# Closing a chain of accumulations bank by bank, and two norms from one set of sums

### Which function is being tuned?

```python
def rmsnorm(x, g):
    y = xf * lax.rsqrt(jnp.mean(xf * xf, axis=-1, keepdims=True) + EPS) * g
def first_block(...):
        x = x + peer_ffn(h2, ...)           # sum over experts of gate * activation * v
    return rmsnorm(x, g_final)
def hybrid_layer(x, ...):
    h = rms_norm(x, norm1_g)
    z = h @ w_in
    ...
    # gated unit of the layer: second norm, then x + (silu(h @ w_gt) * (h @ w_up)) @ w_ffn_out
def second_block(x, ...):
    for l in range(2):
        x = hybrid_layer(x, ...)
    return x
```

### What does the change do?

The last three units of `peer_v` and of `ffn_out` run bank by bank: all three units into the first bank, then into the second, and so on. At the first block's end X is added up per bank and multiplied by the final gain into a new tile XG; ACT squares both X and XG, and from the four sums comes one root that holds both norms. The turns of the first layer read XG, and X is made of XG afterwards. The fillers of the final norm go. In both layers ACT and DVE prepare the layer's second and third units at other places in their programs.

```diff
 KF = D_FF // P
 KEEP_WARM = 8
+CLOSING = 3
 SKEW = 384
...
         self.hidden = self.pair("hidden", [P, KF, TOKENS], at=overlay)
         at = self.addr(self.gates2)
+        self.XG = self.place("X_gained", [P, TILES, D], at=at + 8192)
         self.sumT = self.pair("sumT", [P, KD, TOKENS], at=at)
...
         self.bias_rows = self.place("bias_rows", [P, SKEW], at=at + 8 * SKEW + 32)
-STATS = {n: i + 1 for i, n in enumerate(("nm", "nx", "nf", "nl", "n1.0", "n2.0", "n1.1", "n2.1"))}
+STATS = {n: i + 1 for i, n in enumerate(("nm", "nx", "nf", "n1.0", "n2.0", "n1.1", "n2.1"))}
 TURNS = {n: 4 * i for i, n in enumerate(("nm", "nx", "nf", "n1.0", "n2.0", "n1.1", "n2.1"))}
...
         last.then_inc(unit_mm, 1)
         at.unit = n + 1
+    def close_banks(key, units, lhs_of, ready_of, banks):
+
+        last_units = range(units - CLOSING, units)
+        ends = [(t, h) for t in range(TILES) for h in range(2)]
+        for t, h in ends:
+            for i in last_units:
+                n = U[key, i]
+                if (t, h) == ends[0]:
+                    pe.wait_ge(*k.lo_ready[n])
+                    pe.wait_ge(*ready_of(i))
+                s, cols = n % SPLIT_SLOTS, slice(h * 512, (h + 1) * 512)
+                last = mm3(banks[t][h][:, :], lhs_of(i).at(lambda x: x[:, t * P:(t + 1) * P]),
+                           Pair(k.unit_hi[s][:, cols], k.unit_lo[s][:, cols]), False, i == units - 1)
+                if (t, h) == ends[-1]:
+                    last.then_inc(unit_mm, 1)
+                    k.mm_done[key, i, t, h] = (unit_mm, n + 1)
+                elif i == units - 1:
+                    last.then_inc(tm_mm, 1)
+                    tm_count[0] += 1
+                    k.mm_done[key, i, t, h] = (tm_mm, tm_count[0])
+        at.unit = U[key, units - 1] + 1
+
     def keep_warm(name):
...
             bank = take(SIDE + k2, (name, k2))
             if k2 == 0 and scaled:
-                pe.wait_ge(k.sem("norm_diag"), STATS[name] - (STATS[name] > STATS["nl"]))
+                pe.wait_ge(k.sem("norm_diag"), STATS[name])
             for j in range(2):
...
     def token_rows(name):
         bank = take(SIDE + 4, (name, "rows"))
-        pe.wait_ge(k.sem("norm_diag"), STATS[name] - (STATS[name] > STATS["nl"]))
+        pe.wait_ge(k.sem("norm_diag"), STATS[name])
         for t in range(TILES):
...
         banks = [[take(SIDE + 2 * t + h, ("peer_v", t, h)) for h in range(2)] for t in range(TILES)]
         pe.wait_ge(k.sem("unit_gated"), units_gated(KEYS - 1))
-        for j in range(KEYS):
+        for j in range(KEYS - CLOSING):
             ep = k.epair[j % 3]
             pe.wait_ge(k.sem("expert_lo"), j + 1)
             one = ep.at(lambda x: x[:, :].unsqueeze(1))
-            tm_unit("peer_v", j, one, 0, 1, 1024, banks, j == 0, j == KEYS - 1)
-        keep_warm("nl")
+            tm_unit("peer_v", j, one, 0, 1, 1024, banks, j == 0, False)
+        close_banks("peer_v", KEYS, lambda j: k.epair[j % 3], lambda j: (k.sem("expert_lo"), j + 1), banks)
     def layer(l):
         name = lambda s: f"{s}.{l}"
         keep_warm(name("n1"))
-        for _ in norm_turns(k.X, name("n1")):
+        for _ in norm_turns(k.XG if l == 0 else k.X, name("n1")):
             pass
...
         del rotation[3:]
         banks = [[take(SIDE + 2 * t + h, (name("ffn_out"), t, h)) for h in range(2)] for t in range(TILES)]
-        for i in range(KF):
-            tm_unit(name("ffn_out"), i, k.hidden, i, 1, 1024, banks, i == 0, i == KF - 1,
-                    lambda c: (k.sem("hidden_lo"), KF * l + c + 1))
+        done = lambda c: (k.sem("hidden_lo"), KF * l + c + 1)
+        for i in range(KF - CLOSING):
+            tm_unit(name("ffn_out"), i, k.hidden, i, 1, 1024, banks, i == 0, False, done)
+        close_banks(name("ffn_out"), KF, lambda i: k.hidden.at(lambda x: x[:, i, :]), done, banks)
     mixer()
...
             if j + 2 < KEYS:
                 expert_hi(j + 2)
-            advance("peer_v", j)
-        norm_stats("nl", k.X, [((t, h), k.over["peer_v", t, h]) for t in range(TILES) for h in range(2)], k.squares2)
+            if j <= KEYS - CLOSING:
+                advance("peer_v", j)
+
+    def both_norm_stats(name):
+
+        sq, pieces = k.small("nl_sq", 4 * TILES), [(h, t) for t in range(TILES) for h in range(2)]
+        activation(k.small(name + "_t", 1), k.ones[:, 0:1], ACT.Sqrt)
+        for i, (h, t) in enumerate(pieces):
+            cols = slice(h * 512, (h + 1) * 512)
+            act.wait_ge(*k.over["peer_v", t, h])
+            activation(k.squares2[:, t, cols], k.X[:, t, cols], ACT.Square, accum_out=sq[:, h * TILES + t:h * TILES + t + 1])
+            act.wait_ge(k.sem("x_gained"), i + 1)
+            a = (2 + h) * TILES + t
+            last = activation(k.squares3[:, t, cols], k.XG[:, t, cols], ACT.Square, accum_out=sq[:, a:a + 1])
+        last.then_inc(k.sem("norm_squares"), 1)
+        roots = k.small("nl_r", 2 * TILES)
+        act.wait_ge(k.sem("norm_sums"), STATS[name])
+        activation(roots, roots, ACT.Sqrt, scale=1.0 / D).then_inc(k.sem("norm_roots"), 1)
     def layer(l):
         name = lambda s: f"{s}.{l}"
-        pieces = [(t, h) for t in range(TILES) for h in range(2)]
         if l == 0:
-            ready = [(th, (k.sem("x_final"), i + 1)) for i, th in enumerate(pieces)]
+            both_norm_stats(name("n1"))
+            key, units = "peer_v", KEYS
         else:
-            ready = [((t, h), k.over[f"ffn_out.{l - 1}", t, h]) for t, h in pieces]
-        norm_stats(name("n1"), k.X, ready, k.squares4)
+            key, units = f"ffn_out.{l - 1}", KF
+            norm_stats(name("n1"), k.X, [((t, h), k.over[key, t, h]) for t in range(TILES) for h in range(2)], k.squares4)
+        advance(key, units - 2)
         for _ in norm_hi(name("n1"), name("norm1"), k.hT2):
             pass
+        advance(key, units - 1)
         def bias_tables():
...
             act.wait_ge(k.sem("ffn_product"), KF * l + i + 1)
             split_hi(k.hidden.hi[:, i, :], k.t2[:, i % 2, :], "hidden_hi")
-        for i in range(KF):
+        for i in range(KF - CLOSING + 1):
             advance(name("ffn_out"), i)
...
         own.then(V.reciprocal(r, r))
         return r
+    def both_norm_sums(name):
+
+        sq, roots = k.small("nl_sq", 4 * TILES), k.small("nl_r", 2 * TILES)
+        one, both = roots[:, 0:TILES], roots[:, TILES:]
+        col = lambda i: sq[:, i * TILES:(i + 1) * TILES]
+        dve.wait_ge(k.sem("norm_squares"), STATS[name])
+        own.then(V.scalar_tensor_tensor(one, col(0), EPS * D, col(1), ALU.add, ALU.add))
+        own.then(V.scalar_tensor_tensor(both, one, EPS, col(2), ALU.mult, ALU.add))
+        V.tensor_tensor(both, both, col(3), ALU.add).then_inc(k.sem("norm_sums"), 1)
+        dve.wait_ge(k.sem("norm_roots"), STATS[name])
+        own.then(V.reciprocal(roots, roots))
+        return both
+
     def norm_diag(name):
-        r = norm_sums(name)
+        r = both_norm_sums(name) if name == "n1.0" else norm_sums(name)
         if name == "nx":
...
         gate_unit(KEYS - 1)
         expert_lo(1)
-        for j in range(KEYS - 1):
+        for j in range(KEYS - CLOSING + 1):
             if j + 2 < KEYS:
                 expert_lo(j + 2)
             advance("peer_v", j)
         dve.wait_ge(k.sem("landed_x_back"), 16 * 2 * TILES)
-        add_wide("peer_v", KEYS - 1)
-        r = norm_sums("nl")
         dve.wait_ge(k.sem("landed_g_final"), 16)
         for t in range(TILES):
             for h in range(2):
                 cols = slice(h * 512, (h + 1) * 512)
-                V.scalar_tensor_tensor(k.X[:, t, cols], k.X[:, t, cols], r[:, t:t + 1], k.g_final[:, cols], ALU.mult,
-                                       ALU.mult).then_inc(k.sem("x_final"), 1)
+                dve.wait_ge(*k.mm_done["peer_v", KEYS - 1, t, h])
+                V.tensor_tensor(k.X[:, t, cols], k.bank[SIDE + 2 * t + h][:, :], k.X[:, t, cols], ALU.add).then_inc(
+                    k.free[SIDE + 2 * t + h], 1)
+                dve.wait_ge(*k.over["peer_v", t, h])
+                V.tensor_tensor(k.XG[:, t, cols], k.X[:, t, cols], k.g_final[:, cols], ALU.mult).then_inc(
+                    k.sem("x_gained"), 1)
     def layer(l):
         name = lambda s: f"{s}.{l}"
+        key, units = ("peer_v", KEYS) if l == 0 else (f"ffn_out.{l - 1}", KF)
         norm_diag(name("n1"))
-        if l == 0:
-            advance("peer_v", KEYS - 1)
-        else:
-            advance(f"ffn_out.{l - 1}", KF - 1)
+        advance(key, units - 2)
         for _ in norm_lo(name("n1"), name("norm1"), k.hT2):
             pass
+        advance(key, units - 1)
+        if l == 0:
+            r = k.small("nl_r", 2 * TILES)
+            dve.wait_ge(k.sem("norm_squares"), STATS[name("n1")])
+            for t in range(TILES):
+                V.tensor_scalar(k.X[:, t, :], k.XG[:, t, :], r[:, t:t + 1], None, ALU.mult)
         V.memset(k.cu[:, :, 0:TAPS2 - 1], 0.0)
...
             advance(*up)
```

(5 more changed lines are left out.)

### What does the profiler show before the change?

One profiled execution on the slowest core, in us unless ns is written; L12 is line 12 of the kernel. 1 busy time (PEld: TensorE's weight loads), 2 busy tenths in 40 slices (PEclk: granted clock), 3 DMA queues, 4 the chain that ended last, 5 costly groups with the idle time before them and its releaser, 6 DMA issues.

```text
span 2168.2 us, 38679 instructions
## 1 busy us (share of the span) xinstructions
PE 2133.6 (98%) x15116; PEld 2002.0 (92%) x15116; DVE 1350.5 (62%) x2654; ACT 1226.9 (57%) x2186; POOL 974.2 (45%) x791
## 2 busy tenths in 40 slices
PE   8999999999999999999999999999999999999999
PEld 7998989999999998888889899999998999899997
DVE  4456555999666756666665765356654854546664
ACT  6668554556777765555555556645445465655443
POOL 5776547998666740000005775550002876561000
PEclk9999999999999999999999999999999999999999
DMA  6543565666444456666665554465665545455665
GB/s 230 155 132 122 168 192 166 196 184 180 143 145 141 144 185 194 194 194 194 193 193 170 180 163 144 137 179 171 186 195 172 174 146 163 138 158 174 186 191 159
DMA packets 103672, 370.16 MB, mean 171 GB/s; under 512 B 11450, under 2 KB 12866, under 8 KB 102980
## 3 DMA queue, kind: packets, MB, share of 16 engines
q1 hardware_dynamic: 103492, 367.69, 55.6%
HBM read 365.53 MB, written 2.11 MB: 170 GB/s over the span
## 4 chain that ended last, share of the span: by engine, by line
PE 87%; DVE 6%; ACT 4%; issue 1%; POOL 1%; DMA 1%; SPq 0%; ACTq 0%; DVEq 0%; POOLq 0%
PE stream_bank L560 16%; PE stream_bank L562 16%; PE stream_bank L561 16%; PE side_bank L560 11%; PE side_bank L562 11%; PE side_bank L561 11%; PE side_bank L869 1%; PE side_bank L868 1%; ACT unit_hi L1130 1%; PE side_bank L638 1%; DVE swa_var L2352 1%; PE side_bank L676 1%; POOL unit_lo L2489 1%; PE side_bank L696 1%; ACT squares L1157 1%
## 5 line engine op out<-in xcount | busy, mean ns | idle before, releaser
L2489 POOL TENSOR_TENSOR unit_lo<-raw,unit_hi 128x512 fp32r<-128x512 f32 (+1 forms) x724 | 934.6, 1318 | 392.9 <-ACT unit_hi L1130 390.8
L1130 ACT ACTIVATE unit_hi<-raw 128x1024 fp32r<-128x1024 f32 (+1 forms) x678 | 708.8, 1046 | 215.1 <-PE side_bank L562 73.3
L1691 DVE TENSOR_TENSOR unit_lo<-raw,unit_hi 128x1024 fp32r<-128x1024 f32 (+1 forms) x316 | 390.0, 1235 | 204.0 <-ACT unit_hi L1130 203.3
L560 PE MATMUL stream_bank<-hT_hi,unit_hi 128*128 128x256 f32 x1360 | 398.6, 293 | 2.9 <-POOL unit_lo L2489 2.9
L562 PE MATMUL stream_bank<-hT_hi,unit_lo 128*128 128x256 f32 x1360 | 384.5, 283 | 0.0
L561 PE MATMUL stream_bank<-hT_lo,unit_hi 128*128 128x256 f32 x1360 | 384.4, 283 | 0.0
L560 PE MATMUL stream_bank<-h2T_hi,unit_hi 128*128 128x256 f32 x1024 | 293.3, 286 | 0.0
L562 PE MATMUL stream_bank<-h2T_hi,unit_lo 128*128 128x256 f32 x1024 | 289.8, 283 | 0.0
L561 PE MATMUL stream_bank<-h2T_lo,unit_hi 128*128 128x256 f32 x1024 | 289.6, 283 | 0.0
L560 PEld LDWEIGHTS stream_bank<-hT_hi,unit_hi 128*128 128x128 f32 x1360 | 260.0, 191 | 10.0 <-issue 5.3
L2564 POOL TENSOR_TENSOR gmlp_ws<-gmlp_ws,layer_consts 128x128 f32<-128x128 f32 x8 | 3.5, 462 | 583.0 <-DMA gmlp_ws<-in_gmlp_ws_dram 583.0
(11 more groups left out here) (369 smaller groups left out, 4698.0 us busy)
## 6 DMA issues: line engine op xcount, KB each, us to landing
raw<-in_peer_u_dram SPq DMA_DIRECT2D x128, 512.0 KB, 3.6
raw<-in_peer_v_dram SPq DMA_DIRECT2D x128, 512.0 KB, 4.2
raw<-in_gate_dram SPq DMA_DIRECT2D x64, 512.0 KB, 3.6
raw<-in_gt_dram SPq DMA_DIRECT2D x44, 512.0 KB, 4.3
raw<-in_up_dram SPq DMA_DIRECT2D x44, 512.0 KB, 4.3
raw<-in_ffn_out_dram SPq DMA_DIRECT2D x44, 512.0 KB, 4.1
raw<-in_branch_dram SPq DMA_DIRECT2D x32, 512.0 KB, 3.6
raw<-in_w_gate_dram SPq DMA_DIRECT2D x24, 512.0 KB, 3.6
```

The source lines that it names most:

```text
L560: mm(out, l.hi, r.hi, start=start, stop=False)
L1130: activation(k.unit_hi[n % SPLIT_SLOTS][:, 0:w], k.raw[n % RAW_SLOTS][:, 0:w], ACT.Copy).then_inc(k.sem("unit_hi"), 1)
L1691: V.tensor_tensor(k.unit_lo[s][:, 0:w], k.raw[n % RAW_SLOTS][:, 0:w], k.unit_hi[s][:, 0:w], ALU.subtract).then_inc(unit_lo, 1)
L2489: last = G.tensor_tensor(k.unit_lo[s][:, cols], k.raw[n % RAW_SLOTS][:, cols], k.unit_hi[s][:, cols], ALU.subtract)
```

### How long did it take before?

| what | value |
|---|---|
| time, median of 3 runs | 2172.87 us (2171.93 to 2174.74) |
| the profiled execution's span | 2168.2 us |
| PE busy | 2133.6 us, 98% |
| DVE busy | 1350.5 us, 62% |
| ACT busy | 1226.9 us, 57% |
| POOL busy | 974.2 us, 45% |
| granted PE clock, every stretch read | 1.00 |
| a layer's stream products | 24 for a unit, 0.12 us apart |
| products of `peer_v` and `ffn_out` | 12 for a unit, 0.227 us apart |
| from the last add's end (2166.05) to the end of the span | 2.1 us |

### Faster or slower?

The kernel needs nearly the same time, 0.36% more.

The changed kernel took 2182.07 us (median of 5 runs, 2180.47 to 2187.07) beside 2174.74 us for the kernel before on the same chip (median of 5, 2171.93 to 2176.57): 7.3 us slower, ratio 1.0036 with a 95% interval of 1.0024 to 1.0047. The profiled execution has a span of 2180.5 us and took 2181.92 us.

What follows compares the result with a forecast made beforehand. PE was taken to be busy 98% of the span, so only its gaps could be won. Terms +2.0 + 3.2 - 0.2 = +5.0 us, plus 0.7 for the clock, gave 2178.6 us, range 2175.5 to 2183.

Steps and rivals of the forecast that it cites:

- The main cause: Both layers: third unit's split behind the norm's lower halves delays load queue, gating weights, POOL's split and PE's fourth unit.
- The turns come 3.9 us earlier in the first layer: Ahead of the first layer: 16 fillers and one root dropped, turns at about 1147.7 instead of 1151.63; gain becomes idle time.
- the terms listed for it: First layer, last product to turns: add and product 0.69 each, square 0.6, five steps about 0.2 each, diagonals 0.48 us.
- 2.0 us of loss: First layer: third unit's split ends at about 1154.6, 2.0 us later than before, and PE's fourth unit with it.
- The second layer wins next to nothing ahead of the turns: Ahead of the second layer: 16 fillers run until 1661.34 whatever the norm does, so the turns win 0.2 us.
- A new wait of 3.2 us in the second layer: Second layer's fourth unit: POOL's first split moves to about 1676.8, PE wants it at 1673.6; 3.2 us lost.
- The end: End of the kernel: the last add and its store stay; 0.2 us taken off.
- 0.7 us for a lower granted clock: First layer: after some 7 us idle in one piece, PE may restart at a lower granted clock; 0.7 us added.
- The strongest way to the other side: First layer: gating weights land in 3.5 us instead of 6.5, second wait half as long, about 2173; no separate chance given.

### Why was the prediction right, and which term was too small?

A few words first. A unit is 128 rows of weights, and its split is the subtraction that makes its lower half; the turns are PE's products that turn X into features by tokens, with which a layer's work on PE begins.

The main cause is the one forecast. The change put the split of a layer's third unit behind the norm's lower halves; the load queue waits for that split ahead of the sixth load and holds the gating weights behind it; POOL masks those weights before it splits the fourth unit; PE waits for that. The kernel went from 2174.74 to 2182.07 us, and with the weights fetched one load earlier, all else of the change kept, it took 2169.39 us. So 12.7 us hung on that one order in the queue: the 7.3 us lost, and a gain of 5.4 us that it had hidden. With the late split on DVE alone, put into the kernel before, the time was 2185.07 us.

- **The turns come 3.9 us earlier in the first layer, and PE gets nothing of it: right.** They moved from 7.84 to 3.90 us after the last product, and the fourth unit from 21.47 to 22.00. The 3.9 is met exactly, but the terms listed for it (0.69 + 0.69 + 0.6 + 5 x 0.2 + 0.48) add up to 3.5 only, so 0.4 of it stands without a source. For the fourth unit 2.0 us of loss were forecast; it was 0.5. The split did end 2.0 us later (8.83 to 10.81), but from its end to PE's fourth unit were 11.2 us instead of 12.6: the issue of the layer's constants took 0.43 us instead of 1.28, and the weights landed in 6.02 instead of 6.53. The forecast took the rest of the chain for fixed, and it was not.
- **The second layer wins next to nothing ahead of the turns, because the fillers run on: right.** 0.4 us, forecast 0.2.
- **A new wait of 3.2 us in the second layer: right.** PE sat idle for 2.97 us there, and its fourth unit began 2.7 us later.
- **The end: 0.2 us forecast to be won, 0.04 measured.**
- **0.7 us for a lower granted clock, in the first layer: the term that was mis-sized.** The forecast gave no working for the 0.7. The clock fell from 1.00 to 0.50 in both waits, not in the longer one alone, and 14 and 27 steps between products took 0.21 us instead of 0.12: 1.3 + 2.6 = 3.9 us. With fillers in the two waits, and PE's fourth units at the same places, the clock stayed at 1.00 and the kernel took 2177.39 us, 4.7 less. The prediction looked for a danger in the long idle only; the short one cost twice as much, because there the clock fell 0.6 us before PE started again, and in the long one 3.5 us before.
- **The strongest way to the other side, weights that land in 3.5 us: did not come.** They landed in 6.02 us. The two layers differ in a point that the forecast did not weigh: in the first, the layer's constants, 960 KB, are fetched between the unit's load and the weights, and in the second nothing is, and there they took 3.7 us. No run moves the constants alone, so that they make the difference is likely and not shown.

The sum was too small by 1.6 us (5.7 forecast, 7.3 measured): the waits came out lower than forecast, 0.5 + 2.7 instead of 2.0 + 3.2, and the clock 3.2 us higher. The two errors have opposite signs, so that the total came this close is in part luck.

The Trainium skill, page "TensorE: Matmul & The Clock Gate", section "Part 1: The HAM clock gate (the "warmup" mystery)", describes two granted rates, half and full, and says that idleness brings the lower one. This trace agrees: 0.50 and 1.00 are the levels behind and ahead of the two waits. The same page of the Trainium skill puts what warming up costs at under 1% of a typical kernel's span; here it is 3.9 of 2182 us, 0.18%, but more than half of what was measured for this change.

One forecast made after the result went wrong. Putting the third unit's preparation back ahead of the norm was expected to win 11.6 us and won 5.7 (2176.39 us). The split then ended 4.4 us earlier, but two loads of 512 KB went out shortly ahead of the weights instead of one, and they landed after 7.67 us; PE still waited 2.9 us in the first layer and the clock still fell. The better cure was the order in the load queue, not the order on DVE. The Trainium skill, page "DMA: Bandwidth & Descriptors", section "Queues, rings and completion order", says that descriptors of one ring are consumed in ring order on each DMA engine. The 7.67 against 6.02 us fit that, and so do 5.5 against 3.7 in the second layer. With one load ahead, though, the first layer's fetch also varied, from 6.02 to 7.03 us over the profiled kernels; and no run here separates waiting behind the loads from sharing bandwidth with them.

### What carries over to other kernels?

Before moving a small operation behind a norm, follow who waits for it through queues that issue in order: here one late subtraction on DVE held back a load, and a fetch that had nothing to do with it stood behind that load. Where a norm gets faster, look at once for the next thing PE needs, since 3.9 us won ahead of the turns became idle three units later. And count an idle of PE twice, once for its length and once for the products that run slowly behind it; where it can't be removed, fillers inside it keep the clock up (4.7 us here), while shortening it in part can leave the clock's cost as it was or raise it: with the first layer's idle cut from 5.66 to 2.9 us there, the slow steps behind it rose from 14 to 27.

### What did the runs show of the hardware that was not expected?

The number of slow products is not in proportion to the idle ahead of them. Behind 1.2 us of waiting (kernel before) the clock stayed at 1.00; behind 5.66 us in the first layer of the changed kernel 14 steps were slow; behind 2.97 us in its second layer, and behind 2.9 us in the first with the third unit's preparation put back ahead of the norm's halves, 27 were. With the late split alone in the kernel before, 5.88 us were followed by 15 and 3.76 us by 22. What counts in these traces is how long before PE's restart the clock fell, 3.5 us in the first layer of the changed kernel and 0.6 in the second.

The clock also falls in places that no edit touched, and in some executions only. PE in 20 us of the mixer and 20 us of the first layer's attention: the kernel before, then the changed kernel for the first stretch and the kernel with fillers in its waits for the second:

```profile
220.00:240.00 20.00, 16.54 (x130) 1.00 0.39 110
1360.00:1380.00 20.00, 20.00 (x147) 1.00 0.40 129
```

```profile
220.00:240.00 20.00, 16.55 (x117) 0.91 0.33 106
1360.00:1380.00 20.00, 20.00 (x134) 0.91 0.43 133
```

A clock of 0.91 over 20 us is at most 20 x 0.09 = 1.8 us. The profile of the changed kernel had such stretches at 20, 60 and 220 us, ahead of all that the change touches, and that of the kernel before had none. The same products of the two traces lie 0.47 us apart at 29.5 us of the kernel before, 2.05 at 44, 3.64 at 114 and 5.15 at 289, and 5.14 at the last product of the first block. So the 5.1 us by which the changed kernel's execution reached that point later are three steps of 1.5 to 1.6 us, one across each slow stretch, and 0.5 us from the first 30 us, where PE waited for other loads.

The same goes for the timed runs. The 28 runs of the kernel before lie between 2169.18 and 2179.86 us, and the time follows the mean granted clock on record for each: the two runs at 1.000 took 2169.18 and 2170.64 us, the five at 0.996 took 2176.85 to 2179.86. What makes the clock fall in one execution and not in the next stays open. A difference between two spans should therefore be taken from a point just ahead of the edit, and two times be read beside the clocks that were granted.
